# High-part products first in each half slot, with a wait of their own

**Profile.** The page is one execution under the profiler, slowest core; times in us unless marked ns, Lnnn a source line. Parts: engine busy times, 40 slices in busy tenths (PEclk is TensorE's granted clock), DMA queues, the critical chain, the costliest instruction groups (busy, mean ns, idle before and its releaser), DMA issues.

```text
span 2085.6 us, 35340 instructions
## 1 busy us (share of the span) xinstructions
PE 2032.8 (97%) x14255; PEld 1846.7 (89%) x14255; DVE 1378.4 (66%) x2026; ACT 1083.6 (52%) x1715; POOL 152.9 (7%) x150
## 2 busy tenths in 40 slices
PE   6999899999999999999999999999999999999998
PEld 5888799889978889989999979997878988999996
DVE  6865778745556677667675556556568676776555
ACT  4676466534443568657444443434457755643442
POOL 0200000000000001620000000000000370000000
PEclk9999999999999999999999999999999999999999
DMA  6443455645754444543645754574434454454553
GB/s 252 166 138 110 163 182 194 213 137 182 254 174 144 160 133 155 176 164 118 206 141 182 244 179 142 188 251 171 153 130 152 152 182 142 142 202 137 186 202 121
DMA packets 273130, 355.75 MB, mean 171 GB/s; under 512 B 10211, under 2 KB 226029, under 8 KB 273005
## 3 DMA queue, kind: packets, MB, share of 16 engines
q1 hardware_dynamic: 271661, 349.75, 49.8%
q0 software_dynamic: 1344, 4.23, 0.7%
HBM read 352.87 MB, written 1.08 MB: 170 GB/s over the span
## 4 chain that ended last, share of the span: by engine, by line
PE 81%; DVE 8%; issue 5%; ACT 3%; DMA 2%; POOL 1%; SPq 1%; DVEq 0%; ACTq 0%; POOLq 0%
PE ps L765 25%; PE ps L767 24%; PE ps L766 24%; DVE ring_r L1787 3%; PE ps L1205 1%; DMA ring<-in_ffn_w_out 1%; ACT ring_hi L1325 1%; DVE conv_s L2254 1%; PE ps L955 1%; POOL small L2495 1%; PE ps L1255 1%; PE ps L1194 0%; PE ps L996 0%; PE ps L1024 0%; PE ps L1009 0%
## 5 line engine op out<-in xcount | busy, mean ns | idle before, releaser
L1787 DVE TENSOR_TENSOR ring_r<-ring,ring_hi 128x1024 fp32r<-128x1024 f32 x602 | 733.1, 1225 | 428.5 <-ACT ring_hi L1325 427.0
L1325 ACT ACTIVATE ring_hi<-ring 128x1024 fp32r<-128x1024 f32 x602 | 633.3, 1059 | 626.1 <-PE ps L767 613.4
L765 PE MATMUL ps<-xT_hi,ring_hi 128*128 128x256 f32 x2784 | 790.6, 284 | 1.5 <-DVE xT_r L1787 1.5
L767 PE MATMUL ps<-xT_hi,ring_r 128*128 128x256 f32 x2784 | 780.5, 280 | 0.0
L766 PE MATMUL ps<-xT_r,ring_hi 128*128 128x256 f32 x2784 | 780.5, 280 | 0.0
L765 PEld LDWEIGHTS ps<-xT_hi,ring_hi 128*128 128x128 f32 x2784 | 524.6, 188 | 16.8 <-issue 12.0
L766 PEld LDWEIGHTS ps<-xT_r,ring_hi 128*128 128x128 f32 x2784 | 524.8, 189 | 0.1
L767 PEld LDWEIGHTS ps<-xT_hi,ring_r 128*128 128x128 f32 x2784 | 524.5, 188 | 0.0
L767 PE MATMUL ps<-ring_hi,tok_r 128*128 128x512 f32 x472 | 186.6, 395 | 0.0
L766 PE MATMUL ps<-ring_r,wide_r 128*128 128x512 f32 x440 | 173.3, 394 | 0.0
L765 PE MATMUL ps<-ring_hi,xT_hi 128*128 128x512 f32 x376 | 154.4, 411 | 8.5 <-DVE ring_r L1787 7.4
(11 more groups left out here) (330 smaller groups left out, 2710.0 us busy)
## 6 DMA issues: line engine op xcount, KB each, us to landing
ring<-in_w_mix_in SPq DMA_DIRECT2D x88, 1024.0 KB, 4.9
ring<-in_ffn_w_in SPq DMA_DIRECT2D x80, 1024.0 KB, 5.0
ring<-in_ffn_w_out SPq DMA_DIRECT2D x44, 1024.0 KB, 4.8
ring<-in_w_branch SPq DMA_DIRECT2D x24, 1024.0 KB, 4.8
ring<-in_w_in SPq DMA_DIRECT2D x22, 1024.0 KB, 5.0
ring<-in_w_ffn_up SPq DMA_DIRECT2D x22, 1024.0 KB, 5.0
ring<-in_w_ffn_down SPq DMA_DIRECT2D x11, 1024.0 KB, 4.8
ring<-in_w_mix_out SPq DMA_DIRECT2D x8, 1024.0 KB, 5.3
```

The source lines that it names most:

```text
L765: pe.matmul(out_, stat[0], mov[0], start=first, stop=False)
L767: return pe.matmul(out_, stat[1], mov[0], start=False, stop=last)
L1325: act.activation(half_of(high_of(s), s, q), half_of(ring[:, s % SLOTS, :], s, q), ACT.Copy).then_inc(w_hi, 1)
L1787: return dve.tensor_tensor(lo, whole, hi.bitcast(F32), ALU.subtract)
```

**Timings so far.**

- median of 3 runs: 2084.81 us (2082.85 to 2085.28)
- profiled execution: 2087.43 us, span 2085.6 us
- granted TensorE clock, mean: 0.992 of full speed
- TensorE matmul (PE) busy: 2032.8 us, 97%
- TensorE weight load (PEld) busy: 1846.7 us, 89%
- VectorE (DVE) busy: 1378.4 us, 66%
- ScalarE (ACT) busy: 1083.6 us, 52%
- chain that ended last: PE 81%, DVE 8%, issue 5%, ACT 3%, DMA 2%

**Reference program.**

```python
def second_block(x, ...):
    for l in range(DEPTH_2):
        x = _layernorm(DEEPNORM_ALPHA * x + FFN_RES * _swiglu(x, ffn1_w_in[l], ffn1_w_out[l]), ln1_g[l], ln1_b[l])
        mix = _hybrid_mixer(x, l, w_mix_in[l], gate_bias[l], ...)   # split(h @ w_in), three branches, merged @ w_out
        x = _layernorm(DEEPNORM_ALPHA * x + mix, ln2_g[l], ln2_b[l])
        x = _layernorm(DEEPNORM_ALPHA * x + FFN_RES * _swiglu(x, ffn2_w_in[l], ffn2_w_out[l]), ln3_g[l], ln3_b[l])
    return x
```

**Change tried.** In chunks of both modes, in the feed-forward's up products and in all but the last three slots of its down products, a half slot first waits for `w_hi` and runs all products with the weights' high part (two of three), then waits for `w_lo` and runs the products with the low part (the third). The number, shapes and operands of the matmuls stay. The row-wise paths (`one_tile`, `first_rows`, `staged_rows`), the first block's branch products and the last three down slots keep one wait and the old order. One wait, `branch1_free`, is added ahead of the first block's output product.

```diff
-            def wait_block(L, s, q, it=0):
+            def wait_block(L, s, q, it=0, part=w_lo):
...
-                pe.wait_ge(w_lo, HALVES * s + last + 1 + it * (HALVES * SLOTS))
+                pe.wait_ge(part, HALVES * s + last + 1 + it * (HALVES * SLOTS))
...
+            def high_products(out_, stat, mov, weights, first):
+
+                pe.matmul(out_, stat[0], mov[0], start=first, stop=False)
+                if weights is stat:
+                    pe.matmul(out_, stat[0], mov[1], start=False, stop=False)
+                else:
+                    pe.matmul(out_, stat[1], mov[0], start=False, stop=False)
+
+            def low_product(out_, stat, mov, weights, last):
+
+                if weights is stat:
+                    return pe.matmul(out_, stat[1], mov[0], start=False, stop=last)
+                return pe.matmul(out_, stat[0], mov[1], start=False, stop=last)
...
-                wait_block(L, s, q)
+                wait_block(L, s, q, part=w_hi)
                 if c.mode == "A":
                     w = block(s, BANK)
-                    for t in range(T):
-                        for k in (2 * q, 2 * q + 1):
-                            mm = product(...)
+                    places = [(t, k) for t in range(T) for k in (2 * q, 2 * q + 1)]
+                    for t, k in places:
+                        mov = [v[:, k, :] for v in w]
+                        high_products(bank(2 * c.pair + t), [a[:, 4 * h + k, t * P:(t + 1) * P] for a in act], mov, mov, h == 0 and k == 0)
+                    wait_block(L, s, q)
+                    for t, k in places:
+                        mov = [v[:, k, :] for v in w]
+                        mm = low_product(bank(2 * c.pair + t), [a[:, 4 * h + k, t * P:(t + 1) * P] for a in act], mov, mov, h == 1 and k == 3)
                 else:
-                    for k in range(KD):
-                        mm = product(...)
+                    mm = features(tiles(2 * c.pair + h)[:, q, :], block(s, TOK), act, q, lambda: wait_block(L, s, q))
                 used(mm, q)
+
+            def features(out_, w, act, q, wait_low):
+
+                for k in range(KD):
+                    stat = [v[:, k, q * P:(q + 1) * P] for v in w]
+                    high_products(out_, stat, [a[:, k, :] for a in act], stat, k == 0)
+                wait_low()
+                for k in range(KD):
+                    stat = [v[:, k, q * P:(q + 1) * P] for v in w]
+                    mm = low_product(out_, stat, [a[:, k, :] for a in act], stat, k == KD - 1)
+                return mm
...                                              # up: the same, wait_part(w_hi), features(...), wait_part(w_lo)
...                                              # downs, i < FFC - 3:
+                        wait_block(None, f["down0"] + i, k, part=w_hi)
+                        places = [operands(i, k, t, n) for t in range(T) for n in range(2)]
+                        for out_, stat, mov in places:
+                            high_products(out_, stat, mov, mov, i == 0 and k == 0)
                         wait_block(None, f["down0"] + i, k)
-                        for t in range(T):
-                            for n in range(2):
-                                mm = down(i, k, t, n)
+                        for out_, stat, mov in places:
+                            mm = low_product(out_, stat, mov, mov, False)
                         used(mm, k)
...
+            pe.wait_ge(branch1_free, 3)
             out_rows(None, out1, 0, lambda: turn_tile(2, xhat, 0))
```

More of the change, by code:

```diff
@@ L844, in half @@
                 s = c.slots[h]
-                wait_block(L, s, q)
+                wait_block(L, s, q, part=w_hi)
                 if c.mode == "A":
                     w = block(s, BANK)
-                    for t in range(T):
-                        for k in (2 * q, 2 * q + 1):
-                            mm = product(bank(2 * c.pair + t), [a[:, 4 * h + k, t * P:(t + 1) * P] for a in act], [v[:, k, :] for v in w],
-                                         h == 0 and k == 0, h == 1 and k == 3)
-                else:
-                    w = block(s, TOK)
-                    for k in range(KD):
-                        mm = product(tiles(2 * c.pair + h)[:, q, :], [v[:, k, q * P:(q + 1) * P] for v in w], [a[:, k, :] for a in act],
-                                     k == 0, k == KD - 1)
+                    places = [(t, k) for t in range(T) for k in (2 * q, 2 * q + 1)]
[6 more added lines that the diff above has]
+                        mm = low_product(bank(2 * c.pair + t), [a[:, 4 * h + k, t * P:(t + 1) * P] for a in act], mov, mov, h == 1 and k == 3)
+                else:
+                    mm = features(tiles(2 * c.pair + h)[:, q, :], block(s, TOK), act, q, lambda: wait_block(L, s, q))
                 used(mm, q)
+            def features(out_, w, act, q, wait_low):
[7 more added lines that the diff above has]
+                return mm
             def up(f, it, js, event=None, midway=None):
@@ L868, in up, with wait_part @@
                         for q in range(HALVES):
[L869 to L877, removed]
+                            def wait_part(part):
+                                if event is not None:
+                                    wait_block(None, s, q, part=part)
+                                else:
+                                    pe.wait_ge(part, HALVES * s + q + 1 + it * (HALVES * SLOTS))
+                            wait_part(w_hi)
+                            used(features(tiles(b)[:, q, :], w, acts["xT"], q, lambda: wait_part(w_lo)), q)
                             if midway and (j, side, q) == (js[0], 0, 0):
@@ L918, in downs, with operands @@
             def downs(f, turn):
+                def operands(i, k, t, n):
+                    w = block(f["down0"] + i, D)
+                    return (bank(DOWN + 2 * n + t), [a[:, 2 * i + k, t * P:(t + 1) * P] for a in (h2_hi, h2_lo)],
+                            [v[:, k, n * BANK:(n + 1) * BANK] for v in w])
                 def down(i, k, t, n):
```

**Estimate beforehand.** The prediction took TensorE to bound the kernel where the change acts; 12.7 us direct plus perhaps 5 us from short pauses, less a third, made about 11 us gained: 2074 us, range 2065 to 2082.

**Effect.** About level: a run takes 0.18% less time than it did.

| | before | after |
|---|---|---|
| median | 2084.32 us (20 runs) | 2080.52 us (20 runs) |
| ratio | | 0.9982, 95% interval 0.9974 to 0.9991 |
| profiled span | 2085.6 us | 2078.6 us |
| granted clock in it | 0.992 | 0.996 |

The change is faster by 3.8 us, or 0.18%, with an interval from 1.9 to 5.4 us. The forecast was 11 us.

What follows compares the result with a forecast made beforehand.

Steps and rivals of the forecast that it cites:

- a second, met wait costs nothing: In every changed half slot, a second wait that is already met was to cost TensorE nothing.
- the 1.87 us of high products cover it: In a changed half slot, 16 of 24 matmuls run before the low part is wanted; waits under 1.87 us should vanish.
- where the waits stand: Before half slots' first products, low-part waits of 8.8 us at 24 places, 0.37 us each, were counted as removable.
- 12.7 us in the forecast's sum: Direct sum before half slots: 8.8 us of low-part waits at 24 places plus 3.9 us, pauses exceeding idle time.
- 5 us more from pauses too short to show: On TensorE, pauses too short to show on PE were to give perhaps 5 us more gain.
- the third given back: A third of the gain was taken off for places where VectorE has no room or the path is not changed.
- the wait added for the first block's banks is free: In the first block, the added wait should be met long before, as VectorE frees the banks while TensorE is a slot further.

Runs made afterwards that it cites:

- second series: The change as it is, run once more against the kernel before: 2082.34 us (11 runs) against 2083.78 us, ratio 0.9993 (0.9984 to 1.0002).

**Why the direction was right and the size wrong.**

**The main cause.** The change lets TensorE start a half slot without its low part, the part of the weights that VectorE makes last, and at full clock that is worth 2.3 us in the profile: 0.79 us in the first block, 0.86 and 0.67 us before the first down slot of the first feed-forward in each of the two mixer layers. No other stretch of matmuls at full clock came out shorter by more than 0.03 us; two came out longer, by 0.21 and 1.21 us, and a second profile of the same kernel has the latter at -0.01. The forecast was 11 us; most of the waits that it priced stand on paths that the change leaves as they were, and half of what vanished on the others came back as later waits for VectorE. With the same product order but the first wait on the low part again (called order-only here), the kernel took 2084.97 us, a ratio of 1.0003 to the kernel before, and the six waits that the change had removed came back. So the gain is the earlier start, and order and second wait cost nothing within the interval of 2 us. Measured against the order-only trace the three places give 1.9 us; the place in the first mixer layer was worth 0.86 against one trace and 0.41 against the other, as its pause hangs on how far TensorE is behind VectorE in that execution.

**Right: a second, met wait costs nothing.** This was read from 87 steps between matmul starts of 0.117 us across several half slots. The order-only kernel, with such a wait in each of 558 half slots, confirms it within 2 us for the whole program.

**Right at five places of six: the low part is what TensorE waited for, and the 1.87 us of high products cover it.** The forecast let every pause shorter than that vanish. In the first block, at 74 us, a pause of 1.15 us did not: TensorE now began the half slot 1.9 us earlier, and 0.47 us of pause stood inside it, before the first low product. The other five went.

**Wrong, the step that failed: where the waits stand.** The forecast took the 12.9 us of waits for the low part at 25 places, set aside the 4.1 us before the very first product, and put the remaining 8.8 us at 24 places into its sum; for places off the changed path it kept only a share of a general third. But 18 of those 24 places, 4.7 us in the profile before, are on paths that keep one wait: fifteen are the last down slots, three in each of five feed-forward layers, and three are row-wise tiles. Only six places with 4.1 us were in reach. Counted from start to start they were 1.04 + 0.34 + 1.15 + 0.80 + 0.86 + 0.67 = 4.9 us, against 12.7 us in the forecast's sum. The timeline would have told which: a line number of a helper (here the one in `product`) is shared by all paths, so its total says nothing of how much of it a change reaches.

**Wrong: 5 us more from pauses too short to show.** The idle time before weight loads that the profile puts to "issue" was 34.3 us at 67 places before and 16.6 + 16.1 = 32.7 us at 65 places after:

```profile
PEld ps L765 <- issue: 16.6, 19, 3.7
PEld ps L771 <- issue: 16.1, 46, 1.9
```

That is 1.6 us less in all, and outside the three places of the gain no stretch at full clock came out shorter by more than 0.03 us, so nothing was gained from such pauses.

**Too small: the third given back.** The forecast's terms, 12.7 and 5 us less a third, give 11.8 us, which it called about 11; the third was meant for unchanged paths and for VectorE together. Of the 4.9 us in reach, 2.5 us, half, went back into waits for VectorE alone. In the first block 2.5 us of pauses vanished by 74 us, but three waits appeared (from start to start): 0.4 us before transposes near 60 us, 0.47 us inside a half slot at 74 us, and 1.03 us for the norms at 89 us. With the first block left in its old order the wait at 89 us did not exist. At 221 us a pause of 0.80 us vanished; one half slot later, at a row-wise tile with the old wait, the pause grew from 0.42 to 1.31 us. There VectorE's next low part set the time: the tile's first product starts 0.25 us behind it before and after the change, and TensorE only waited later.

**Right: the wait added for the first block's banks is free.** Ahead of the out product TensorE now goes from the last branch matmul at 221.10 us to the first product at 221.22 us without a pause.

**What the measured size holds besides.** The first series gave 3.8 us (1.9 to 5.4), the second 1.4 us (-0.4 to 3.3), and the trace says 2.3 us, inside both intervals. Part of the first series is its higher mean clock (0.9947 against 0.9938 in the second). Span times granted clock, averaged over the executions, puts the change 1.0 and 1.6 us under the kernel before, each give or take 0.5 us, so the size at full clock is known only as some 1 to 2.3 us. That 2080.52 us lies inside the forecast's range, 2065 to 2082 us, is luck: the second series, at 2082.34 us, lies outside.

**What to carry to other kernels.**

Before pricing a total of waits, list its places one by one and mark which lie on code that the change touches; when a helper records every operation, go by time and stage and not by line. A wait removed ahead of an engine is kept only if the next thing that engine needs is also early: ask at each place what sets the next wait. And splitting a dependency in two helps by the part that comes later only while the earlier part has work enough behind it: with the last down slots reordered as well the kernel took 2079.80 us, as two matmuls of 0.23 us could not hide a high part of 1.06 us, and 2.7 us came where 6 were expected.

**What the runs showed of the hardware.**

In these traces the granted clock dropped from 2.4 to 1.2 GHz around waits of TensorE, but not each time around the same wait. After the same wait of 3.0 us for VectorE, the next 10 us had a mean granted clock of 0.67 in the kernel before (from 721.9 us), 1.00 in the first profile of the change (from 720.4 us), 0.67 in the second (from 716.6 us) and 1.00 in the order-only kernel (from 721.4 us). The dip of the kernel before cost 2.9 us, more than the whole change gains. The Trainium skill, "TensorE: Matmul & The Clock Gate", section "What's actually happening", calls the number of matmuls at the low clock variable from run to run; the two profiles of one kernel agree, with 54 and 37 matmuls in those 10 us.

Matmuls also keep slightly different paces in different executions at a granted clock of 1.00: a thousand matmuls of a feed-forward's up products (1500 to 2500) took 118.67 us in the kernel before and in the first profile of the change, 117.33 in the second, and 120.00 in the order-only kernel. That is 1.3 us either way with no pause and the clock at 1.00 throughout, and the cause is open.
